# Mixture-of-experts with 32-slot groups, and filter spectra computed at other places

## What was changed

It has four parts. (a) The filters are multiplied by the reciprocal of their magnitude sums in time, by VectorE, and their spectra are computed in four portions: one between the two halves of the router, one ahead of the expert loop's first token collection, two after the loop; ScalarE copies them out. (b) After 4 fixed experts, those with over 32 tokens go first, in wide pairs as before; the others go in fours of 32 slots: their weights still pass in pairs through the ring, but the collection of tokens, the transposed weights of the picks and the adding of outputs are done once per four. The list of experts for fetching is made after the first collection is under way. (c) The slot arithmetic has more operations for the new order and the operations of the list moved behind it. (d) Two weight pieces take later places in the order of fetching (the convolution's output weight and the attention's), and the others move up.

```diff
+NARROW = 32
+FIXED = 4
+MAXHOT = 2 * T // (NARROW + 1)
+PAIRS, MAXPAIRS = EXPERTS // 2, (EXPERTS + EXTRA) // 2
+MINWIDE, MAXWIDE = FIXED // 2, (FIXED + EXTRA + MAXHOT + 1) // 2
...
+        pieces += ada_of[0] + [("o0", A["w_conv_out"][0].rearrange("(k p) n -> p k n", p=P))] + ada_of[1]
+        pieces += [("g10", kpiece(w_in, g0 + D)), ("g11", kpiece(w_in, g0 + D + 512))]
         pieces += ada_of[2]
-        pieces += [("wo0", kpiece(A["w_out"][0], 0)), ("wo1", kpiece(A["w_out"][0], 512))]
-        place1 = {n: (i % SLOTS, i // SLOTS + 1) for i, (n, _) in enumerate(pieces)}
-        base_use = [len([1 for i in range(len(pieces)) if i % SLOTS == s]) for s in range(SLOTS)]
+        pieces += [("o1", A["w_attn_out"][0].rearrange("(k p) n -> p k n", p=P)),
+                   ("wo0", kpiece(A["w_out"][0], 0)), ("wo1", kpiece(A["w_out"][0], 512))]
+        order1 = (0, 1, 2, 3, 4, 5, 0, 1, 2, 3, 4, 5, 0, 1, 2, 3, 4, 5, 0, 1, 2, 3, 4, 5, 0)
...
-            filter_spectra(0)
-            filter_spectra(1)
+            pe.wait_ge(ev("stage_ready"), 2)
...
             route(0, rb)
+            filter_spectrum(0, 0)
             half_T("rn", scratch, "rn_ready", 1)
...
+            def both_narrow(bank_, lhs, slots, cols, nk, done, a):
+                for k in range(nk):
+                    for h in range(2):
+                        w = ring[:, slots + h, :].rearrange("p (k n) -> p k n", k=nk)
+                        r = slice(CAP * a + NARROW * h, CAP * a + NARROW * (h + 1))
+                        last = mm(psum[r, bank_, :], lhs[:, k, r], w[:, k, cols], k, nk)
+                last.then_inc(ev(done), 1)
...
+            everyday.append((2, 3, 4, 5, 6, 7))
+            filter_spectrum(0, 1)
             pe.wait_ge(ev("pairx_ready"), 2)
             rows_T(0, KD).then_inc(ev("rowsT_full"), 1)
...
+            with pe.Fori(n_wide, n_iter, 2) as i:
+                landed_both(0, i)
+                pe.wait_ge(ev("rowsT_ready"), i + 1)
+                pe.wait_ge(ev("mixed"), 4 * i + 1)
+                both_narrow(3, xT, 0, slice(0, FF), KD, "gate_full", 0)
+                landed_both(2, i)
+                pe.wait_ge(ev("mixed"), 4 * i + 2)
+                both_narrow(4, xT, 2, slice(0, FF), KD, "up_full", 0)
+                pe.wait_ge(ev("pairx_ready"), 2 * i + 4)
+                rows_T(0, 4)
+                pe.wait_ge(ev("hid_ready"), i + 1)
+                pe.wait_ge(ev("mixed"), 4 * i + 4)
+                pe.sem_inc(pe_step, 1)
+                narrow_T(0)
+                landed_both(4, i)
+                pe.wait_ge(ev("hidT_ready"), i + 1)
+                for n in range(2):
+                    both_narrow(5 + n, hidT, 4, slice(n * 512, (n + 1) * 512), 4, f"down_full{n}", 0)
+                landed_both(0, i + 1)
+                both_narrow(3, xT, 0, slice(0, FF), KD, "gate_full", 1)
+                landed_both(2, i + 1)
+                both_narrow(4, xT, 2, slice(0, FF), KD, "up_full", 1)
+                pe.wait_ge(ev("pairw_ready"), 2 * i + 4)
+                pe.wait_ge(ev("mixed"), 4 * i + 3)
+                pe.sem_inc(pe_step, 1)
+                for t in range(NT):
+                    last = nc.tensor.transpose(psum[:, 7, t * P:(t + 1) * P], pairw[:, t, :], ident[:, :])
+                last.then_inc(ev("pairT_full"), 2)
+                rows_T(4, KD).then_inc(ev("rowsT_full"), 2)
+                pe.wait_ge(ev("hid_ready"), i + 2)
+                pe.sem_inc(pe_step, 1)
+                narrow_T(1)
+                landed_both(4, i + 1)
+                pe.wait_ge(ev("hidT_ready"), i + 2)
+                for n in range(2):
+                    both_narrow(5 + n, hidT, 4, slice(n * 512, (n + 1) * 512), 4, f"down_full{n}", 1)
+                pe.wait_ge(ev("pairT_ready"), i + 2)
+                for n in range(2):
+                    pe.wait_ge(ev(f"y_ready{n}"), i + 2)
+                    for t in range(NT):
+                        mm(psum[:, MIX_BANK[n, t], :], pairT[:, t * P:(t + 1) * P], yrow[:, n * 512:(n + 1) * 512], 0, 1) \
+                            .then_inc(ev("mix_full"), 1 if n or t else 5)
...
+            filter_spectrum(1, 0)
+            filter_spectrum(1, 1)
...
-            with sp.Fori(1, STEPS - 1) as i:
+            for i in range(1, FIXED // 2):
                 expert_step(i, (2 * i, 2 * i + 1))
-            sp.wait_ge(ev("trips_ready"), 1)
-            n_iter = sp.value_load(trips[0:1, 0:1], min_val=STEPS, max_val=MAXSTEPS)
-            with sp.Fori(STEPS - 1, n_iter) as i:
+            sp.wait_ge(ev("trips_ready"), 2)
+            n_iter = sp.value_load(trips[0:1, 0:1], min_val=PAIRS, max_val=MAXPAIRS)
+            with sp.Fori(FIXED // 2, n_iter) as i:
...
-            def filter_out(o):
+            def filter_norm(o):
 
                 last(V.tensor_scalar(rn, full(dve, f"habs{o}"), EPS, None, ALU.add), f"habs{o}")
                 v(V.reciprocal(rn, rn))
-                for part in range(2):
-                    full(dve, f"sp{o}{part}1")
-                    for fr in range(NT):
-                        last(V.tensor_tensor(spec[:, o, part, fr, :], full(dve, f"sp{o}{part}{fr}"), rn, ALU.mult), f"sp{o}{part}{fr}")
+                for t in range(NT):
+                    for m in (2 * o, 2 * o + 1):
+                        v(V.tensor_tensor(filt[:, t, m, :], filt[:, t, m, :], rn, ALU.mult), "ed_ready" if t and m % 2 else None)
...
+            n_extra, n_hot, after, np_, nw_, wn_ = (stat(nm, 1) for nm in ("n_extra", "n_hot", "after", "np", "nw", "wn"))
+            over = stat("over", 8)
+            v_pair(V.tensor_scalar(over[:, 0:4], iota[:, 0:EXTRA:2], upto[:, EXPERTS - 1:EXPERTS], None, ALU.is_lt))
+            v_pair(V.tensor_scalar(over[:, 4:8], iota[:, 0:16:4], hot_upto[:, EXPERTS - 1:EXPERTS], None, ALU.is_lt))
+            v_pair(V.tensor_reduce(n_extra, over[:, 0:4], AX.X, ALU.add))
+            v_pair(V.tensor_reduce(n_hot, over[:, 4:8], AX.X, ALU.add))
+            v_done()
+            v_pair(V.scalar_tensor_tensor(wn_, n_hot, 2.0, n_extra, ALU.mult, ALU.add))
+            v_pair(V.scalar_tensor_tensor(after, n_extra, 2.0, hot_upto[:, EXPERTS - 1:EXPERTS], ALU.mult, ALU.add))
+            v_pair(V.tensor_scalar(wn_, wn_, 2.0, float(FIXED), ALU.mult, ALU.add))
+            v_pair(V.tensor_scalar(np_, n_extra, float(PAIRS), None, ALU.add))
+            v_pair(V.tensor_scalar(n_extra, n_extra, 2.0, None, ALU.mult))
+            v(V.tensor_tensor(lead, hot_upto, hot0, ALU.subtract))
+            v(V.tensor_tensor(place, iota[:, 0:EXPERTS], lead, ALU.subtract))
+            v(V.tensor_scalar(place, place, after, None, ALU.add))
+            v(V.scalar_tensor_tensor(lead, lead, n_extra, place, ALU.add, ALU.subtract))
+            v(V.scalar_tensor_tensor(lead, lead, float(FIXED), hot0, ALU.add, ALU.mult))
+            v(V.tensor_tensor(place, place, lead, ALU.add))
+            v(V.tensor_copy(place[:, 0:FIXED], iota[:, 0:FIXED]))
...
+            v(V.tensor_scalar(nw_, wn_, 0.5, None, ALU.mult))
+            v(V.tensor_copy(trips[:, 0:1], np_[0:1, :]))
+            v(V.tensor_copy(trips[:, 1:2], nw_[0:1, :]), "trips_ready")
...
+            xe = rt[:, 928:928 + EXPERTS + EXTRA]
+            big = arena2[:, 2048:2048 + (EXPERTS + EXTRA) * EXPERTS].rearrange("p (x e) -> p x e", e=EXPERTS)
+            v(V.tensor_tensor(big, rep_(iota[:, 0:EXPERTS + EXTRA], 2, [P, EXPERTS + EXTRA, EXPERTS]), rep_(place, 1, [P, EXPERTS + EXTRA, EXPERTS]), ALU.is_equal))
+            v(V.tensor_tensor(big, big, rep_(iota[:, 0:EXPERTS], 1, [P, EXPERTS + EXTRA, EXPERTS]), ALU.mult))
+            v(V.tensor_reduce(xe, big, AX.X, ALU.add))
+            more, bigx = hot0[:, 0:EXTRA], big[:, 0:EXTRA, :]
+            v(V.tensor_tensor(bigx, rep_(iota[:, 0:EXTRA], 2, [P, EXTRA, EXPERTS]), rep_(upto, 1, [P, EXTRA, EXPERTS]), ALU.is_ge))
+            v(V.tensor_reduce(more, bigx, AX.X, ALU.add))
+            v(V.tensor_scalar(more, more, float(EXPERTS - 1), None, ALU.min))
+            v(V.scalar_tensor_tensor(more, iota[:, 0:EXTRA], n_extra, more, ALU.is_lt, ALU.mult))
+            v(V.tensor_tensor(xe[:, FIXED:FIXED + EXTRA], xe[:, FIXED:FIXED + EXTRA], more, ALU.add))
+            v(V.tensor_copy(elist[:, :], xe[0:1, :]), "trips_ready")
```

More of the change, by code:

```diff
@@ L309, in build @@
                   ("wkv", kpiece(w_in, 3 * CH, 2 * KV * HD)), ("filt4", A["hf_w4_2"][0]),
[L310 to L314, removed]
-        pieces += ada_of[2]
-        pieces += [("wo0", kpiece(A["w_out"][0], 0)), ("wo1", kpiece(A["w_out"][0], 512))]
-        place1 = {n: (i % SLOTS, i // SLOTS + 1) for i, (n, _) in enumerate(pieces)}
-        base_use = [len([1 for i in range(len(pieces)) if i % SLOTS == s]) for s in range(SLOTS)]
+                  ("g00", kpiece(w_in, g0)), ("g01", kpiece(w_in, g0 + 512))]
+        pieces += ada_of[0] + [("o0", A["w_conv_out"][0].rearrange("(k p) n -> p k n", p=P))] + ada_of[1]
+        pieces += [("g10", kpiece(w_in, g0 + D)), ("g11", kpiece(w_in, g0 + D + 512))]
+        pieces += ada_of[2]
```

(120 more changed lines are left out.)

20 lines of the change are left out of this document (12 added, 8 removed).

## The program it belongs to

```python
def hierarchical_moe(...):
    g_sel = argmax(xt @ w_group + b_group)          # one of 4 groups
    e_in = (xt @ w_expert + b_expert)[group g_sel]  # 8 experts of it
    top_val, top_idx = lax.top_k(e_in, 2)
    weights = p_group[:, None] * jax.nn.softmax(top_val, axis=-1)
    ...                                             # sort the 512 assignments by expert
    hmid = jax.nn.silu(xb @ w_gate[e]) * (xb @ w_up[e])
    y = (hmid @ w_down[e]) * wt[:, None]            # per expert, added to its tokens

def implicit_filters(...):
    k = jnp.concatenate([fwd, jnp.zeros_like(fwd[:1]), bwd[:0:-1]], axis=0)
    k = k / (jnp.sum(jnp.abs(k), axis=0, keepdims=True) + EPS)
    return jnp.fft.rfft(k, axis=0)
```

## Where the time went without the edit

| | |
|---|---|
| median of 3 runs | 1711.34 us |
| profiled execution: its time, its span | 1716.98 us, 1715.1 us |
| TensorE busy (matmul), share of the span | 1466.4 us, 85% |
| VectorE busy, share | 882.0 us, 51% |
| ScalarE busy, share | 320.0 us, 19% |
| mean memory traffic | 330 GB/s |
| mean granted TensorE clock | 0.932 of full |
| expert pieces fetched (gate, up, down) | 32 each, 2 MB |

### Profiler output for the unedited kernel

One profiled execution on the slowest core, in us unless ns is written; L12 is line 12 of the kernel. 1 busy time (PEld: TensorE's weight loads), 2 busy tenths in 40 slices (PEclk: granted clock), 3 DMA queues, 4 the chain that ended last, 5 costly groups with the idle time before them and its releaser, 6 DMA issues. The chain is left out here.

```text
span 1715.1 us, 18177 instructions
## 1 busy us (share of the span) xinstructions
PE 1466.4 (85%) x6234; PEld 821.3 (48%) x6234; DVE 882.0 (51%) x2004; ACT 320.0 (19%) x639; POOL 502.2 (29%) x540
## 2 busy tenths in 40 slices
PE   8999989999999999989999998584849493939476
PEld 6866655343434344448865778531314141414122
DVE  3987034232222323236126369997484939481844
ACT  3123313001111101030134011411212121221010
POOL 3000000000000000000000025777777767777773
PEclk9999998999999999999999999887979797969699
DMA  9639493999999999974220229999999999999996
GB/s 320 253 114 388 160 367 150 427 425 429 428 429 428 428 428 428 424 277 179 99 98 1 87 75 382 405 409 409 409 409 409 409 407 410 409 393 409 410 397 265
DMA packets 135279, 565.40 MB, mean 330 GB/s; under 512 B 11498, under 2 KB 17431, under 8 KB 122733
## 3 DMA queue, kind: packets, MB, share of 16 engines
q1 hardware_dynamic: 60588, 295.66, 43.0%
q0 software_dynamic: 74416, 268.84, 39.7%
q10 hardware_dynamic: 208, 0.09, 0.0%
HBM read 563.49 MB, written 1.06 MB: 329 GB/s over the span
## 5 line engine op out<-in xcount | busy, mean ns | idle before, releaser
L1016 PE MATMUL psum<-ring,arena 128*128 128x512 f32 x772 | 352.8, 613 | 170.4 <-DMA ring<-in_peer_v_dram,attnT 170.4
L409 PE MATMUL psum<-ring,arena 128*64 128x512 f32 (+1 forms) x1552 | 343.8, 594 | 1.4 <-DVE arena L1822 1.4
L2117 DVE CUSTOM_DVE_ANT_0 scratch<-ring,psum 128x1024 f32<-128x1024 f32 x216 | 259.9, 1220 | 160.6 <-DMA ring<-in_peer_u_dram,attnT 152.7
L1016 PEld LDWEIGHTS psum<-ring,arena 128*128 128x128 f32 x772 | 148.8, 196 | 371.8 <-issue 229.6
L1162 POOL DMA_INDIRECT dft<-in_peer_u_dram,attnT x10 | 9.5, 950 | 1006.5 <-DVE attnT L2087 1002.3
L409 PE MATMUL psum<-actT,ring 128*128 128x256 f32 (+1 forms) x1424 | 261.5, 346 | 7.5 <-issue 3.9
L409 PEld LDWEIGHTS psum<-actT,ring 128*128 128x128 f32 x1424 | 234.1, 194 | 35.1 <-issue 11.5
L1162 POOL DMA_INDIRECT ring<-in_peer_v_dram,attnT x218 | 209.8, 962 | 71.6 <-issue 58.1
L1162 POOL DMA_INDIRECT ring<-in_peer_u_dram,attnT x216 | 204.8, 948 | 86.0 <-issue 47.1
L409 PEld LDWEIGHTS psum<-ring,arena 128*64 128x64 f32 (+1 forms) x1552 | 110.6, 137 | 219.2 <-issue 205.8
L1439 ACT ACTIVATE arena<-ident,attnT 128x128 f32<-128x128 f32 x226 | 85.8, 398 | 275.0 <-PE psum L1016 272.9
(11 more groups left out here) (390 smaller groups left out, 1428.7 us busy)
## 6 DMA issues: line engine op xcount, KB each, us to landing
ring<-in_w_gate_dram SPq DMA_DIRECT2D x32, 2048.0 KB, 12.5
ring<-in_w_up_dram SPq DMA_DIRECT2D x32, 2048.0 KB, 16.5
ring<-in_w_down_dram SPq DMA_DIRECT2D x32, 2048.0 KB, 14.2
ring<-in_w_in_dram SPq DMA_DIRECT2D x15, 2048.0 KB, 16.4
ring<-in_ada_w_dram SPq DMA_DIRECT2D x12, 2048.0 KB, 11.4
ring<-in_w_out_dram SPq DMA_DIRECT2D x4, 2048.0 KB, 8.0
ring<-in_peer_wq_dram SPq DMA_DIRECT2D x4, 2048.0 KB, 13.2
ring<-in_w_attn_out_dram SPq DMA_DIRECT2D x2, 2048.0 KB, 8.2
```

The costliest lines, as they stand in the source:

```text
L409: return nc.tensor.matmul(o, lhsT, rhs, start=(k == 0), stop=(k == n - 1))
L1016: last = nc.tensor.matmul(psum[:, 4 + 2 * t + n, :], diag[:, i, :], rowbufs[b][:, n * 512:(n + 1) * 512], start=first, stop=final)
L2117: V.tensor_tensor_reduce(dotjunk[:, i % junk, :], rowbufs[b], x, 1.0, 0.0, ALU.mult, ALU.add, dots[:, t, k:k + 1]).then_inc(ev("dotted"), 1)
```

## Timing with the edit

Change in run time: +0.63%.

The changed kernel takes 1725.17 us (median of 14 runs, 1720.26 to 1728.88), the kernel before 1714.36 us (1707.05 to 1720.44) in as many. The ratio is 1.0063, 95% interval 1.0047 to 1.0079. I had predicted 1705.5 us.

What follows compares the result with a forecast made beforehand. In the expert loop TensorE and the weight transfers were taken as limits 1% apart, with transfers the limit after the change; 6 - 2 + 1 + 0.5, about 6 us gained, gave 1705.5 us, range 1697 to 1714 us.

Steps and rivals of the forecast that it cites:

- The routing: Routing ahead of the expert loop: filling TensorE's waits keeps the clock up, about 2 us; near 1 us gained in all.
- The spectra taken out of the early stretch: Ahead of the attention scores: 13.90 us of TensorE's work becomes an idle wait for VectorE's norms; gain 0.7 us.
- The clock behind that wait: Early stretch: the clock may fall in TensorE's idle wait for the filters' norms; 2 to 3 us lost.
- The loop: Expert loop: fours cut TensorE's work, bytes stay, so transfers set the time: 461 us in place of 467, gain 6 us.
- The longer slot arithmetic: Routing: some twenty operations near 0.2 us take 4 us, and the deferred list gives part of it back.
- After the loop: Behind the expert loop: two portions of spectra cover the 5 us wait for the norms; nothing to 1 us gained.
- The way to slower that I named: Expert loop: waits for weights lower the clock to near 0.8; narrow pairs cost 45 us more, 1756 us; chance of slower 0.12.
- The order of weights: Weight fetching: the other order meets no wait of TensorE, so it changes nothing.

## Afterwards

### Why the prediction was wrong

I had forecast 1705.5 us, a gain of about 6 us (the terms 6 - 2 + 1 + 0.5 add up to 5.5), and the change lost 10.8 us, 1725.17 against 1714.36 us. The main cause of the loss is the new handling of the filters: put alone into the kernel before, it took 1724.58 us, 1.0077 of its time (1.0058 to 1.0096), and with it undone the rest of the change took 1713.85 us, 1.0015 (1.0003 to 1.0027). It costs by a new wait and added products ahead of the expert loop, and by a lower clock behind a wait in the early stretch. The gain that the loop was to bring against that did not come. The terms one by one, with the lengths of stretches from one trace of each kernel:

- **The routing, forecast as a gain near 1 us, lost 10.2 us.** This is the step that failed. From the transposes of the first normed half to the first gate product it took 39.32 us before and 49.48 us after. I read TensorE's idle time there as room and did not ask who empties the banks of the inserted products. About 6.6 us are a new wait: the loop starts only when all of banks 2 to 7 have been read, and ScalarE copied the second portion of spectra out only after the routing softmax, at 288.97 us, while the tokens were ready at 284.6 us; the other 2.4 us passed between the copy's end and the gate product. With that one copy moved ahead of the softmax the first gate product waited 1.40 us and not 7.99 us, and the ratio fell from 1.0063 to 1.0023. Another 3.4 us are the portion itself: TensorE was already busy up to the collection of tokens, so products put in front of it delayed it by their length. Without the portion only 1.8 us of them would have come back, because the slot arithmetic was done no earlier.
- **The spectra taken out of the early stretch gained 0.45 us, where I said 0.7 us.** That was right: VectorE's norms, which now precede the scores, take as long as the spectra did, and 13.90 us of work became a wait of 13.22 us. Where spectra and scaling had overlapped, norm and scores stand one after the other.
- **The clock behind that wait: right in kind, undersized.** I counted 2 to 3 us. The scores took 7.66 us and not 4.07 us at a granted clock of 0.50, and the whole stretch from the scores to the normed tokens 3.7 us more than before (99.58 against 95.87 us). In the kernel with the moved copy, 13 us of useless products in the wait made this stretch 5.4 us shorter, and the ratio went from 1.0023 to 0.9978 (0.9962 to 0.9993). The Trainium skill, page "TensorE: Matmul & The Clock Gate", in "Part 1: The HAM clock gate (the "warmup" mystery)", says that the low clock is the default and that activity lifts it; the runs agree, with a granted clock of 0.50 behind the wait and 1.00 behind the useless products.
- **The loop: the limit was right, the gain of 6 us was not there.** This is the second term that failed. Narrow pairs need 25.2 us of TensorE, as forecast (25 to 26.5 us), but with 12.58 MB to fetch they take 29.4 us, against 29.15 us before. With a sixth of the bytes left out the loop took 417.87 us in place of 463.16 us, so the gain that the fours make is held back by the transfers. I had forecast 461 us for the loop in place of 467; to the end of the last adding products it measured 466.9 us, and 466.6 us before. The transfers were undersized: the last up products started 436.75 us after the first fetch of the loop, and 14 2/3 pairs at 428 GB/s are 431 us. In the kernel with the filters' part undone, where this took 436.6 us, the stream ran at 321 GB/s from 285 to 290 us and at 419 to 426 GB/s from 310 to 430 us, and each wait ends only when a whole piece has landed. The first gate products also took 9.2 us and not 7 at the lower clock. The Trainium skill, page "Perfetto Trace Analysis", in "Roofline", bounds a lone core by its 16 DMA engines at about 435 GB/s; the 428 GB/s here lie 1.6% below that.
- **The longer slot arithmetic was put at 4 us, partly given back.** With the filters' part undone the collection waited 4.08 us for it. In the changed kernel the arithmetic ended at 277.8 us, ahead of the products that held TensorE until 279.6 us, so it cost nothing there. The losses of the parts therefore don't add up.
- **After the loop I expected nothing to 1 us; the runs show about 1 us.** In the traces of before and after, the second block's first projection started 0.95 us later relative to the loop's end, as the portions take 7.1 us where TensorE had waited 5.4 us for a norm, and from it to that block's first attention scores it took 118.60 us in place of 123.51 us. More than half of this is not the change's doing: the kernel before with the order of weights alone took 120.88 us there. What remains is a wait of 2.04 us of TensorE for VectorE's copy of the keys, which all three kernels without portions of spectra behind the loop have (120.9 to 123.5 us), and none of the five with them (118.6 us). That the portions shift the rotation of the banks, so that the keys' bank is no longer the next one wanted, was only argued.
- **The way to slower that I named, a low clock inside the loop, did not happen.** TensorE waited up to 2.82 us for weights in the pairs, yet the granted clock from 430 to 740 us was 0.97, and the transfers hid what it lost.
- **The order of weights: nothing, as said.** Alone it gave 1.0001 (0.9985 to 1.0017).

### What to carry to other kernels

Before you move work into another engine's idle time, follow its output too: who empties the bank, behind what that engine stands then, and which later wait counts that bank. Here, 13.90 us of TensorE's work beside a long VectorE chain was nearly free and kept the clock up; taken away, it left a wait as long and a slower engine behind it. Where two limits lie 1% apart, relieving one of them is worth at most that 1% until the other is cut as well.

### What the runs showed of the hardware

- Put into a wait of 13 us, 15 useless products of 128x512 (13.04 us together) raised the granted clock behind it from 0.50 to 1.00. They were worth 5.4 us on the following 100 us of TensorE's work, and 0.45% of the kernel.
- In the narrow pairs of the loop TensorE waited 1.1 to 2.8 us at a time for weights and was busy 92.14 of 100 us; the granted clock there was 0.97. In the routing, from 240 to 276 us, the granted clock was 0.76 before the change, 0.86 with the order of weights alone, 0.81 after it, and 0.95 with the early copy and the useless products. What decides it there is not shown.
- Two experts' products on 32 columns each take what they took on 64: 7.06 us for 32 rows of the trace, against 7.09 us. What the fours save is only what is done once per step.
